# Reordering the tail of a mixer: output products, gate sums, column sums and head normalisation

### What does this kernel compute?

```python
for layer in range(2):
    mod = cond @ w_ada[layer] + b_ada[layer]
    shift_m, scale_m, gate_m, shift_f, scale_f, gate_f = split(mod, 6)
    h = rms_norm(x, norm_mix_g[layer]) * (1.0 + scale_m) + shift_m
    (cb, cc, cx, su, sv, aq, ak, av, ag, ar, hq, hf, hi, hg) = split(h @ w_in[layer], split_points)
    y_conv = short_conv_mixer(cb, cc, cx, conv_w[layer])
    y_sgu = spatial_gating_mixer(su, sv, ...)
    y_gla = gla_mixer(...)      # rms_norm(o, norm_g) * silu(r), by heads of 64
    y_hgrn = hgrn2_mixer(...)   # the same ending
    mixed = concatenate([y_conv, y_sgu, y_gla, y_hgrn]) @ w_out[layer]
    x = x + gate_m * mixed
    h = rms_norm(x, norm_ffn_g[layer]) * (1.0 + scale_f) + shift_f
    y = swiglu(h, ...) if layer == 0 else moe_swiglu(h, ...)
    x = x + gate_f * y
```

### What was edited?

After `heads_out`, TensorE now does the output product of the first token tile for k = 0 and 1, then the sums over the heads' squares, then k = 2 and 3, and only then gate sums and column sums (before: column sums, gate sums, head sums, k = 0 to 3). The products of t = 1 follow behind the wait for "heads_read" as before. VectorE normalises the heads before it carries out the gates, and the columns last (before: columns, gates, heads). `out_product` is split into `out_tile` calls of one token tile; its other callers get the order they had.

```diff
                 heads_out()
-                if l == 0:
-                    column_sums(at["ada", 0, 1][-1], mod_sum[1])
-                else:
-                    column_sums(at["ffn", 0] + FIRST_GROUP + 2 * NSLOT - 1, mod_sum[1])
-                gate_sums(mod_sum[1])
-
+                g.wait("half_ready")
+                out_tile(at["out", l], 0, range(KD // 4))
                 for j in range(2):
                     pe.wait_ge(sems("sq_ready"), 2 * l + j + 1)
                     b = take("act")
                     root_unit[l, j] = g.units - 1
                     filled(mm(b[:, :], bones[:, :], osq[:, j, :], start=True, stop=True))
-                g.wait("half_ready")
-                out_product(at["out", l], range(KD // 2), lambda: pe.wait_ge(sems("heads_read"), 2 * (l + 1)))
+                out_tile(at["out", l], 0, range(KD // 4, KD // 2))
+                last_sum = at["ffn", 0] + FIRST_GROUP + 2 * NSLOT - 1 if l else at["ada", 0, 1][-1]
+                pe.wait_ge(sems(f"free{slot_of[last_sum]}"), use_of[last_sum] + 1)
+                gate_sums(mod_sum[1])
+                column_sums(last_sum, mod_sum[1])
+                pe.wait_ge(sems("heads_read"), 2 * (l + 1))
+                out_tile(at["out", l], 1, range(KD // 2))
                 g.wait("o8_ready")
-                out_product(at["out", l], range(KD // 2, KD))
-
-            def out_product(n0, ks=range(KD), before_second=None):
-
-                def product(t, k, hh):
+                for t in range(NT):
+                    out_tile(at["out", l], t, range(KD // 2, KD))
+
+            def out_tile(n0, t, ks):
+
+
+                def product(k, hh):
...
-                for k in ks:
-                    landed(pe, n0 + k // 3)
+                if t == 0:
+                    for k in ks:
+                        landed(pe, n0 + k // 3)
+                        for hh in range(2):
+                            product(k, hh)
+                else:
                     for hh in range(2):
-                        product(0, k, hh)
-                if before_second is not None:
-                    before_second()
-                for hh in range(2):
-                    for k in ks:
-                        product(1, k, hh)
+                        for k in ks:
+                            product(k, hh)
+
+            def out_product(n0):
+
+                for t in range(NT):
+                    out_tile(n0, t, range(KD))
...
-                columns_out(l, 1)
-                gate_out(l, 1, gate)
-
                 for j in range(2):
                     by_act(root_unit[l, j])
                     g.done(v.reciprocal(orc[:, j, :], orc[:, j, :]))
                     g.done(v.tensor_tensor(osq[:, j, :], bank[6 + j][:, :], orc[:, j, :], ALU.mult), "heads_read")
                     g.done(v.tensor_tensor(ym_t[:, 4 + j:8:2, :], osq[:, j, :].rearrange("p (n t) -> p n t", n=2),
                                            pf[:, R8 + j:R8 + 4:2, :], ALU.mult), "o8_ready" if j else None)
+                gate_out(l, 1, gate)
+                columns_out(l, 1)
```

### What did one profiled run look like?

One profiled execution on the slowest core, in us unless ns is written; L12 is line 12 of the kernel. 1 busy time (PEld: TensorE's weight loads), 2 busy tenths in 40 slices (PEclk: granted clock), 3 DMA queues, 4 the chain that ended last, 5 costly groups with the idle time before them and its releaser, 6 DMA issues.

```text
span 2329.3 us, 32066 instructions
## 1 busy us (share of the span) xinstructions
PE 2221.3 (95%) x13601; PEld 1451.9 (62%) x13601; DVE 674.5 (29%) x1416; ACT 333.5 (14%) x863; POOL 10.0 (0%) x36
## 2 busy tenths in 40 slices
PE   4999999999899999999999999999999999789999
PEld 3676777776666664445554544456577766557776
DVE  5762133352400011001100111145421225842222
ACT  2211000320200000000000000121311122431111
POOL 0000000000000000000000000000000000000000
PEclk9989999998899999999999999999999999899999
DMA  9743577510699979998999899933134345013430
GB/s 405 310 190 143 198 309 296 227 70 1 246 425 396 385 317 382 424 423 350 424 424 425 351 421 425 413 118 136 54 136 162 139 179 197 28 42 148 153 145 18
DMA packets 55410, 584.44 MB, mean 251 GB/s; under 512 B 6256, under 2 KB 6640, under 8 KB 8304
## 3 DMA queue, kind: packets, MB, share of 16 engines
q1 hardware_dynamic: 53424, 577.86, 61.3%
q10 hardware_dynamic: 1856, 4.68, 0.5%
HBM read 581.47 MB, written 1.05 MB: 250 GB/s over the span
## 4 chain that ended last, share of the span: by engine, by line
PE 89%; DVE 7%; ACT 1%; issue 1%; DMA 1%; DVEq 0%; SPq 0%; ACTq 0%
PE bank L884 20%; PE bank L1074 16%; PE bank L898 9%; PE bank L1093 6%; PE bank L689 6%; PE bank L715 5%; PE bank L1010 4%; PE bank L854 4%; PE bank L1104 3%; PE bank L1021 2%; PE bank L1037 2%; PE bank L1054 1%; PE bank L1128 1%; PE bank L659 1%; PE bank L672 1%
## 5 line engine op out<-in xcount | busy, mean ns | idle before, releaser
L884 PE MATMUL bank<-h_t,ring 128*128 128x256 f32 x2112 | 466.2, 379 | 0.0
L884 PEld LDWEIGHTS bank<-h_t,ring 128*128 128x128 f32 x2112 | 401.8, 190 | 79.2 <-issue 28.6
L1074 PE MATMUL bank<-ring,scr 128*32 128x256 f32 (+1 forms) x3696 | 342.9, 381 | 0.0
L1074 PEld LDWEIGHTS bank<-ring,scr 128*32 128x32 f32 (+1 forms) x3696 | 198.7, 121 | 128.6 <-issue 36.2
L898 PE MATMUL bank<-ring,proj 128*128 128x512 f32 x528 | 237.5, 593 | 0.2
L1850 DVE SCALAR_TENSOR_TENSOR proj<-bank,cols,proj 128x254 f32<-128x254 f32 (+1 forms) x176 | 76.9, 478 | 344.5 <-ACT proj L2714 339.9
L898 PEld LDWEIGHTS bank<-ring,proj 128*128 128x128 f32 x528 | 100.3, 190 | 100.0 <-issue 95.1
L1990 DVE TENSOR_TENSOR scr<-scr,bank 128x128 f32<-128x128 f32 x105 | 30.3, 288 | 427.7 <-ACT scr L2749 427.7
L689 PE MATMUL bank<-ring,h_t 128*128 128x384 f32 (+1 forms) x448 | 139.3, 472 | 0.2 <-DVE scr L2151 0.2
L715 PE MATMUL bank<-h_t,ring 128*128 128x256 f32 x576 | 128.7, 384 | 3.0 <-DVE proj L1690 3.0
L1093 PE MATMUL bank<-ring,proj 128*96 128x512 f32 x268 | 126.2, 602 | 0.0
(11 more groups left out here) (472 smaller groups left out, 2029.5 us busy)
## 6 DMA issues: line engine op xcount, KB each, us to landing
ring<-in_stream SPq DMA_DIRECT2D x317, 1536.0 KB, 9.6
scr<-in_stream SPq DMA_DIRECT2D x25, 1536.0 KB, 12.0
proj<-in_stream SPq DMA_DIRECT2D x24, 1536.0 KB, 11.7
gate<-in_b_ada ACTq DMA_DIRECT2D x3, 512.0 KB, 10.4
cols<-in_cols SPq DMA_DIRECT2D x1, 1093.5 KB, 6.6
x<-in_x ACTq DMA_DIRECT2D x1, 1024.0 KB, 12.4
out<-x SPq DMA_DIRECT2D x4, 256.0 KB, 2.0
ws<-in_sgu_w ACTq DMA_DIRECT2D x2, 256.0 KB, 10.7
```

What stands on the lines that cost most here:

```text
L884: last = mm(b[:, u * T:(u + 1) * T], w[:, u, k, :], h_t[:, k, :], start=(k == 0), stop=(k == KD - 1))
L1074: last = mm(bank[i % 3][row_:row_ + width, 0:2 * P].rearrange("p (u f) -> p u f", u=2), hg[:, k, lo:lo + width], w[s_][:, :, k, :], start= ...
```

### What were the times without the change?

| | |
|---|---|
| median of three | 2333.35 us |
| profiled execution | 2331.12 us, span 2329.3 us, mean granted clock 0.979 |
| TensorE busy | 2221.3 us (95%) |
| VectorE, ScalarE busy | 674.5 us (29%), 333.5 us (14%) |
| the chain that ended last | TensorE 89%, VectorE 7% |
| layer 0: heads' last matmul, column sums, gate sums, head sums begin | 151.31, 153.45, 160.29, 163.85 us |
| layer 1: column sums, gate sums, head sums begin | 544.38, 551.23, 554.78 us |
| one reciprocal of VectorE over 128x512 | 3.35 us |
| clock over 544 to 550, 550 to 554, 554 to 558 us | 0.50, 0.50, 0.67 |

### What was predicted before the run?

The prediction took TensorE to bound both layers' mixer tails, with its clock as second limit. Savings of 5.0 and 7.5 us, 12.5 less 3 for column sums, left 9.5 us: 2324 us, 8 times in 10 between 2319 and 2329.

### What happened to the run time?

The edit hardly moved the run time (-0.39%).

The changed kernel took 2326.63 us (median of nine, 2319.16 to 2329.5) against 2333.57 us for the kernel before, run beside it. The ratio is 0.9961, 95% interval 0.9951 to 0.9972, so it is 6.5 to 11.4 us faster. The runs of the changed kernel spread over ten microseconds, and they go with the mean granted clock: 0.981 at 2319.16 us, 0.976 at 2329.5 us. The profiled run is the fastest (span 2317.4 us, before 2329.3 us), so its trace flatters the change.

The account below looks back on a forecast made before the run.

Parts of the forecast that it names:

- The stall: In both tails, TensorE's wait for VectorE's reading of the heads, 2.07 and 2.03 us, nearly vanishes as reciprocals start earlier.
- the slow passes that stood behind the stall in layer 1: Layer 1's tail before: a clock of 0.61 over 4 us after the 2 us stall, costing about 2 us.
- The clock behind the heads: Both tails: heads leave TensorE at 1.2 GHz; products restore the clock after 4.5 us, first eight passes taking about 5.7 us.
- The column sums at the upper clock: In each tail, column sums behind dense products run at the upper level and take 3.5 us, half of 6.99.
- The clock behind the column sums: In the tails, one-column matmuls between dense ones lower the clock in most cases; 3 us taken off for both layers.
- The size: Tails save 5.0 us in layer 0 and 7.5 in layer 1, all on the chain; 12.5 less 3 leaves 9.5 us.
- The way to the slow side: Products don't restore the clock or column sums drop it longer: nearly whole tail slow, some 4 us lost per layer, 2341 us.

### Why was the prediction right, and where its steps were off?

The prediction was 2324 us, 2319 to 2329, and faster; the kernel took 2326.63 us, 0.9961 (0.9951 to 0.9972) of the kernel before beside it. The main cause is the one it named: in both layers the tail of the mixer lost a stall and time at the lower clock. A tail is the time from the end of the heads to the first matmul of the next norm; TensorE works in it without pause but for the stall. Together the two tails took 86.6 and 86.8 us in two traces of the kernel before and 75.2 and 79.2 us in two of the kernel after. The stalls fell from 4.1 and 4.0 us to 0.65 and 0.3 us. What the lower clock cost, the length of a tail times what its mean clock lacks to 1, fell from 13.5 us in both to 5.3 and 9.6 us. The work that is left when both are taken off stayed at about 69 us.

**The stall.** It said that the wait of 2 us for VectorE's reading of the heads would nearly vanish, as the reciprocals start earlier and end under other work. It did: 0.33 us and less in each tail. Taking the stall away with the column sums left in front made the kernel 3.9 us faster than the kernel before (ratio 0.998, 0.9963 to 0.9996). Putting the stall back, by asking for the head sums two matmuls later, left 2.9 us of gain over the kernel before (0.999, 0.9978 to 1.0002), where the changed kernel had 6.9 and 9.5 us in two sets of runs. The prediction had also counted the slow passes that stood behind the stall in layer 1, where the last 48 passes (two to a float32 matmul) took 22.56 instead of 20.87 us. With only the stall away the 64 passes of products ran through in 27.63 us in both layers, 0.43 us each, so these slow passes went too.

**The clock behind the heads.** It said that the heads leave TensorE at the lower clock, and that the first eight passes of products would bring it back and take 5.7 us. They took 5.37 us in layer 0 and 5.40 in layer 1 in one trace, and 6.47 and 5.40 in the other. The Trainium skill, on the page TensorE: Matmul & The Clock Gate, section Part 1: The HAM clock gate, has the clock throttled by default and released by activity, at 1.2 or 2.4 GHz, with the number of slow matmuls varying between runs of one kernel. In layer 0 the traces agree: 0.55 over the first 3.74 us of products and 1.00 over the next 8.33, and 5.37 against 6.47 us for the same eight passes in two runs. In layer 1 the step failed. There the heads ran at a clock of 1.00 in both traces of the changed kernel, and the clock fell within the products themselves (0.50 from 538.5 to 541.1 us in the first trace), so that they took 5.40 us and not 3.60. That the predicted 5.7 us nearly came out there too is luck.

**The column sums at the upper clock.** It put them at 3.5 us; they took 3.63 in three tails of four and 4.38 in the fourth, against 6.99 before.

**The clock behind the column sums.** It said that they would bring it down in most cases and took off 3 us for both layers. The last 48 passes took 20.87 us at the full clock in one tail of four, and 22.56, 22.56 and 23.45 us in the others, 1.7 to 2.6 us more each, which fits. In the tail with 23.45 us the clock fell while the column sums still ran, and no stall stood there, so a stall is not needed for it. That the column sums themselves are the reason was not settled: strewing them among the products laid a 3.88 us stall bare, and that stall was followed by slow passes as well.

**The size.** The sum of 12.5 us less 3 us, 9.5 us, stands against 11.4 and 7.4 us in the tails and 6.9 us by the medians (the interval of the ratio is 6.5 to 11.4 us). The predicted 2324 us was 2.6 us low. The step that was off is the reading that a saving in the tails arrives alone and whole at the end and that one trace gives the time. Between the tails the kernel after took 346.8 us in both traces, against 348.9 and 348.8 us before, 2 us that the prediction didn't have. Behind layer 1's tail it took 1743.2 and 1748.7 us, against 1740.4 and 1744.5 us before. These partly cancel, and that the total came so near owes something to that. The spans of the changed kernel's two traces differ by 11.8 us, more than the whole change.

**The way to the slow side.** It put nearly the whole new tail at the lower clock at some 4 us lost per layer, 2341 us. That was far too little: 69 us of work would take 138 us at half speed, 51 us more than the tails took before, by this estimate some 2385 us. It did not happen.

**What stays open.** How much of the clock's share is due to the new order rather than to the absent stall. By medians on one chip the kernel with only the stall away took 2332.4 us and the changed one 2326.75, but the tails in their traces were 79.3 against 79.2 and 75.2 us, and the intervals of the ratios overlap. Nor is it shown or excluded that the new order lengthens the part behind the tails.

### What carries over to other kernels?

Where an engine waits for a chain on another, start that chain first and put work that depends on nothing into the wait. Moving the column sums back to the front cost 17 us: about 7 us were stalls that they had covered, 5.7 to 6.4 us the sums' own lower speed (6.98 and 6.70 us instead of 3.63 to 4.38). Matmuls of few columns took half the time where the clock was up, but the products that came first in their place took 5.4 to 6.5 us instead of 3.6, so count both sides. A stall of 2 us may have a slow stretch behind it, of 1.7 us here in one layer of two. Where the clock falls at other points from run to run, take two traces before a difference of some microseconds is given to a cause.

### What did the runs show of the hardware that was not expected?

TensorE can be busy all the time and still lose its clock: in the heads of layer 1 before, small matmuls, most of them with 16 columns, kept it busy for 10.13 of 10.13 us at a mean clock of 0.76, while in the profiled run of the changed kernel the same matmuls ran at 1.00 and took 8.05 us, and the clock fell only behind them, among matmuls with 512 columns:

```profile
534.25:544.38 10.13, 10.13 (x273) 9.15 (x272) 0.35 (x1) 1.87 (x3) 0.00 (x0) 0.76 0.01 3
```

```profile
529.42:537.47 8.05, 8.05 (x274) 7.25 (x273) 0.35 (x1) 1.87 (x3) 0.00 (x0) 1.00 0.02 4
```

A stall of 2.07 us in layer 0 before was followed by full speed (48 passes in 20.87 us), one of 2.03 us in layer 1 was not (22.56 us); a second trace of the same kernel shows the same (2.08 us and 20.87, 1.91 us and 22.56). And the time of one and the same kernel went with its mean granted clock: the changed kernel took 2319.0 us at 0.981 and 2331.8 us at 0.974.
